# A decoder layer on eight cores: the bias of the last LayerNorm moved from DVE to GpSimd

## The edit

DVE's step `x = x + b2` is taken out; GpSimd waits for DVE's product with `g2`, adds `b2`, and the store waits for GpSimd. On GpSimd the add of tile c stands after the reciprocal deviation of tile c + 1.

```diff
             def store(bi, c):
                 t0 = BLOCKS[bi][0] + 128 * c
                 rows = TILES[bi][c]
-                sp.wait_ge(dve_done, at("dve", "ln2", bi, c))
+                sp.wait_ge(pool_done, at("pool", "out", bi, c))
                 sp.dma_start(out=o_y[t0:t0 + rows, :], in_=tile_strm(bi, c)[0:rows, :]).then_inc(out_y[c], 16)
...
             for c in range(4):
                 rstd("ln1", 0, c)
+            def ln2_bias(bi, c):
+
+                p = TILES[bi][c]
+                x = tile_strm(bi, c)[0:p, :]
+                g.wait_ge(dve_done, at("dve", "ln2", bi, c))
+                if (bi, c) == (0, 0):
+                    g.wait_ge(ld_ln2, 48)
+                pool(g.tensor_tensor(out=x, in0=x, in1=b2[0:p, :], op=ALU.add).then_inc(pool_done, 1))
+                pool.mark("out", bi, c)
+
+            def ln2(bi):
+                last = len(TILES[bi]) - 1
+                rstd("ln2", bi, 0)
+                for c in range(last + 1):
+                    if c < last:
+                        rstd("ln2", bi, c + 1)
+                    ln2_bias(bi, c)
             for bi in range(4):
                 if bi:
-                    for c in range(4):
-                        rstd("ln2", bi - 1, c)
+                    ln2(bi - 1)
                 if bi < 3:
                     for c in range(len(TILES[bi + 1])):
                         rstd("ln1", bi + 1, c)
                     load_p(bi + 1)
-            for c in range(5):
-                rstd("ln2", 3, c)
+            ln2(3)
...
                     tt(x, x, g2[0:p, :], ALU.mult)
-                    yield
-                    tt(x, x, b2[0:p, :], ALU.add)
                     dve.mark("ln2", bi, c)
                     yield
```

## The program it belongs to

```python
def layer_norm(x, g, b):
    mu = jnp.mean(xf, axis=-1, keepdims=True)
    ...
    return (xc * lax.rsqrt(var + LN_EPS) * g.astype(jnp.float32) + b.astype(jnp.float32)).astype(x.dtype)
...
x1 = layer_norm(DN_ALPHA * x + mix, ln1_g, ln1_b)
ff = jnp.square(jax.nn.relu(x1 @ w_up + b_up)) @ w_down + b_down
ple = jax.nn.sigmoid(x1 @ w_ple_gate + b_ple_gate) * (p @ w_ple)
x2 = layer_norm(DN_ALPHA * x1 + ff + ple, ln2_g, ln2_b)
```

## Where the time went without the edit

| | before |
|---|---|
| time, median of 3 runs | 1237.06 us (1232.73 to 1309.15) |
| profiled execution: its time | 1234.33 us |
| profiled execution: span of the slowest core (core 4) | 1232.8 us |
| spans of the eight cores | 1221.7 to 1232.8 us |
| mean granted TensorE clock, by core | 0.896 to 0.902 |
| PE busy | 979.1 us (79%) |
| DVE busy | 747.0 us (61%) |
| ACT busy | 289.5 us (23%) |
| POOL (GpSimd) busy | 114.8 us (9%) |
| chain that ended last, by engine | PE 57%, DVE 29%, issue 6%, ACT 3%, DMA 2% |

### One profiled run, no edit

One profiled execution on the slowest core, in us unless ns is written; L12 is line 12 of the kernel. 1 busy time (PEld: TensorE's weight loads), 2 busy tenths in 40 slices (PEclk: granted clock), 3 DMA queues, 4 the chain that ended last, 5 costly groups with the idle time before them and its releaser, 6 DMA issues.

```text
span 1232.8 us, 17843 instructions; the slowest of 8 cores (1221.7 to 1232.8 us)
## 1 busy us (share of the span) xinstructions
PE 979.1 (79%) x5729; PEld 494.4 (40%) x5729; DVE 747.0 (61%) x1152; ACT 289.5 (23%) x440; POOL 114.8 (9%) x158
## 2 busy tenths in 40 slices
PE   1489607684335999986599999999999999999992
PEld 0144304352213455543244444344443444775440
DVE  6767885375541644437547846876477874761348
ACT  0242212434211423210142013300133001441010
POOL 5003410000000030002000001010010100100003
PEclk9789857796555999989699999999999999999996
DMA  9960099000061489948443335823357233444211
GB/s 165 161 78 2 1 137 103 19 1 18 8 95 27 86 122 123 125 93 172 142 148 104 105 101 161 249 94 120 112 164 248 64 112 108 145 164 137 69 60 71
DMA packets 97658, 129.89 MB, mean 105 GB/s; under 512 B 7008, under 2 KB 87776, under 8 KB 97056
## 3 DMA queue, kind: packets, MB, share of 16 engines
q1 hardware_dynamic: 80032, 91.97, 23.9%
q0 software_dynamic: 17536, 36.78, 22.5%
HBM read 154.64 MB, written 25.54 MB: 146 GB/s over the span
## 4 chain that ended last, share of the span: by engine, by line
PE 57%; DVE 29%; issue 6%; ACT 3%; DMA 2%; SPq 1%; DVEq 1%; another core or an unknown queue 1%; POOL 0%; ACTq 0%; POOLq 0%
PE psa L1288 35%; PE psb L1288 21%; DVE strm L517 4%; DVE k L517 4%; DVE hid L517 3%; DVE lst L543 2%; DVE strm L527 1%; DMA ring<-sc_w_up 1%; DVE strm L523 1%; DVE dd L523 1%; DVE vg L517 1%; DVE vst L543 1%; DVE Hp L517 1%; DVE vb L517 1%; DVE k L737 1%
## 5 line engine op out<-in xcount | busy, mean ns | idle before, releaser
L1288 PE MATMUL psa<-x1T,ring 128*128 128x512 bf16 (+1 forms) x1280 | 231.2, 339 | 9.0 <-ACT rl L1075 5.2
L1288 PE MATMUL psb<-ring,hid 128*128 128x512 bf16 x1024 | 229.4, 379 | 0.0
L1288 PEld LDWEIGHTS psa<-x1T,ring 128*128 128x128 bf16 x1280 | 121.0, 98 | 118.7 <-issue 25.2
L1288 PEld LDWEIGHTS psb<-ring,hid 128*128 128x128 bf16 x1024 | 99.3, 98 | 118.6 <-issue 1.7
L517 DVE TENSOR_TENSOR hid<-rl 128x512 bf16<-128x512 f32 (+1 forms) x160 | 94.2, 589 | 71.3 <-ACT rl L1075 60.9
L1075 ACT ACTIVATE rl<-psa,cst 128x512 f32<-128x512 f32 (+1 forms) x160 | 96.8, 605 | 147.5 <-PE psa L1288 97.0
L1075 ACT ACTIVATE sig<-psa,bhalf 128x512 f32<-128x512 f32 (+1 forms) x100 | 60.5, 605 | 146.3 <-PE psa L1288 133.6
L1075 ACT ACTIVATE pgt<-pgt 128x512 f32<-128x512 f32 (+1 forms) x34 | 21.4, 629 | 310.0 <-DVE pgt L517 310.0
L527 DVE SCALAR_TENSOR_TENSOR mgt<-sig,psa 128x512 f32<-128x512 f32 (+1 forms) x65 | 38.0, 584 | 67.8 <-PE psa L1288 56.6
L517 DVE TENSOR_TENSOR pgt<-psa,bpg 128x512 f32<-128x512 f32 (+1 forms) x34 | 23.5, 691 | 89.8 <-PE psa L1288 89.0
L1288 PE MATMUL psa<-xJ,Wub 128*128 128x512 bf16 (+1 forms) x160 | 42.2, 432 | 42.9 <-DMA xJ<-xT 28.7
(11 more groups left out here) (188 smaller groups left out, 1185.3 us busy)
## 6 DMA issues: line engine op xcount, KB each, us to landing
ring<-sc_w_up SPq DMA_DIRECT2D x128, 256.0 KB, 4.1
ring<-sc_w_down SPq DMA_DIRECT2D x128, 256.0 KB, 3.6
sc_w_up<-w_up POOLq DMA_DIRECT2D x8, 1024.0 KB, 52.0
sc_w_down<-w_down POOLq DMA_DIRECT2D x16, 512.0 KB, 60.2
strm<-x_tok SPq DMA_DIRECT2D x16, 512.0 KB, 12.8
o_y<-strm SPq DMA_DIRECT2D x16, 512.0 KB, 3.5
xJ<-xT POOLq DMA_DIRECT2D x3, 1024.0 KB, 29.7
Wgb<-w_in POOLq DMA_DIRECT2D x2, 1024.0 KB, 13.4
```

The lines of the kernel that those rows point to most:

```text
L1288: return t.matmul(out, lhsT=lhsT, rhs=rhs, start=start, stop=stop, **kw)
```

## Forecast, written ahead of the run

DVE was taken to set the pace in the up-projections of blocks 1 to 3 and to work alone in the tail, the store behind it. From 1237 us, 7 us and 3 us came off: 1227 us, range 1219 to 1240.

## On the chip

Slower: a run takes 0.69% more time than it did.

The changed kernel took 1243.46 us (median of 8 runs; the kernel before 1234.2 us in its 8 runs). The ratio of the comparable runs is 1.0069, 95% interval 1.0054 to 1.0085: 0.7% slower, about 8.5 us. The forecast was 1227 us, 10 us less than the 1237 us that it started from. One of the 8 runs of each kernel fell in a slower state, in which half of the cores have a lower clock (1380.71 and 1309.15 us); the ratio leaves it out. The mean granted TensorE clock of the cores is the same in both profiled executions (0.897 to 0.902 now, 0.896 to 0.902 before).

The account below looks back on a forecast made before the run.

Parts of the forecast that it names:

- In the middle DVE paces TensorE; taking four steps per block away brings about 7 us.: Up-projections of blocks 1 to 3: DVE-paced turns cost 0.40 us over TensorE's pace, up to 9.6 us; 7 us counted.
- GpSimd yields to DVE.: GpSimd beside a working DVE: its one-column power takes 1.53 us instead of 0.57 us, so GpSimd is the one that waits.
- An add takes about 2 us on GpSimd.: GpSimd's 1024-column add: at least 0.9 us from a memset of 4096 columns in 3.6 us, estimated 2 us with two inputs.
- The tail loses 6.6 us on DVE and gets 4 us back: 3 us gained.: After the last matmul: DVE loses five adds of 1.33 us, GpSimd's last two adds give back about 4 us; net 3 us.
- The strongest way to the other side: both engines hinder each other, stores and then weight loads come late, 1250 us.: Long f32 operations: adds of 6 us or more delay stores, then weight loads, some 5 us per block; slower had 5%.

## Looking back

### Why the prediction was wrong

**The main cause.** GpSimd's add holds up DVE. While the 2.3 to 2.9 us add reads SBUF, DVE's squarings (one after each relu, with two inputs in SBUF; each frees a buffer for ScalarE) and its `tensor_scalar` don't proceed: a squaring of 0.69 us took 1.87 us and ended 0.54 us behind the add. The squarings grew by 16.4 us and `tensor_scalar` by 5.1 us, as much as the 20.8 us of adds taken from DVE. With memsets of about the add's length in its place, which write SBUF and read nothing, and every wait kept, the squarings had their old length and the kernel took 1227.4 us, 0.7% less than before, where the change took 0.7% more. So the add's reading costs about 1.4%, some 17 us, and 16.0 us of it show in the three up-projections (4.3 + 4.3 + 7.4 us). With the add cut to one column, so that its length is gone too, the kernel took 1223.1 us, 1.0% less than before.

**"In the middle DVE paces TensorE; taking four steps per block away brings about 7 us."** The gain was there, and larger: with the one-column add the up-projections of blocks 1 to 3 came out 2.7 + 3.8 + 2.5 = 9.0 us shorter than before. What failed is that the hold was put at nothing here: with the full add they came out 1.8 + 0.8 + 5.4 = 8.0 us longer, so the full add took 17.0 us. It costs more than the busy times say (DVE is busy only 2.4 us more), since a 1.33 us step that could run in its own turn is replaced by waits inside the squarings that release ScalarE and TensorE: TensorE's wait for ScalarE rose from 5.2 to 15.0 us. In block 3, where each turn has two squarings, two 0.43 us squarings with their gap went from 0.97 to 2.93 us.

**"GpSimd yields to DVE."** This is the step that failed. The sum has no term for what GpSimd's adds do to DVE, neither in the up-projections nor in the tail, and this reading is the only ground given for that. It was read from GpSimd's one-column power, 0.57 us "with DVE waiting" and 1.53 us beside a working DVE. But DVE was not waiting beside the 0.57 us: it ran an add with one input in PSUM and then statistics. Beside the 1.53 us it ran a product of two SBUF tiles:

```profile
1204.76 0.69 DVE L517 TENSOR_TENSOR strm<-psb,strm 128x512 f32<-128x512 f32 x1
1205.25 0.57 POOL L491 TENSOR_TENSOR lrs<-lrs,mhalf 128x1 f32<-128x1 f32 x1
...
1207.58 1.23 DVE L517 TENSOR_TENSOR strm<-strm,bg 128x1024 f32<-128x1024 f32 x1
1207.71 1.53 POOL L491 TENSOR_TENSOR lrs<-lrs,mhalf 128x1 f32<-128x1 f32 x1
```

So what counts is which DVE instruction stands beside it, and these rows show one direction only, a GpSimd instruction that begins second and waits. An add that begins first holds DVE as well. The trace of before has a hint of that direction in its first microseconds on core 4:

```profile
3.22 11.85 DVE L523 TENSOR_SCALAR dd<-cst 128x16 f32<-128x16 f32 x1 [3.22 <-DMA cst<-cst]
15.18 0.17 DVE L523 TENSOR_SCALAR dd<-dd 128x16 f32<-128x16 f32 x1
```

A `tensor_scalar` of 16 columns took 11.85 us and the next 0.17 us. In the same stretch GpSimd issued loads and ran its memsets, the last of which ends at 15.10 us; the long `tensor_scalar` ends at 15.07 us. On all eight cores it ends at 15.07 to 15.09 us, and in the kernel with memsets in the add's place one core starts it at 4.07 us and still ends it at 15.09 us. That fits a DVE that is stopped by GpSimd, though no run shows it to be the cause: the row spans several instructions of GpSimd, where the holds measured above end with one.

The Trainium skill states this direction too. Its page "SBUF — State Buffer", section "Who interferes with whom": "A DVE instruction with two SBUF inputs contends with a GpSimd instruction that reads SBUF", and not with one that only writes; by the same section `tensor_scalar` can run in a two-port mode, in which it contends with GpSimd, and whichever issues first keeps the shared ports for its whole instruction. The traces agree in all three: with memsets in the add's place the squarings kept their 0.69 us; `tensor_scalar` was still held (1.57 us instead of 0.81 us); and cutting the add into four pieces shortened the hold (a squaring of 0.93 us instead of 1.87 us) and brought the time to that of before, ratio 0.9998. In which mode `tensor_scalar` ran, no trace shows.

**"An add takes about 2 us on GpSimd."** An estimate from a memset. It took 2.33 us with DVE out of the way and 2.6 to 2.9 us behind a squaring. The Trainium skill's page "GPSIMD Engine Reference", section "3.1 Elementwise — side-by-side cycle accounting", gives 4497 ns for 2048 f32 columns; by half of that, an estimate of 2.25 us, the trace nearly agrees. The size was a minor error.

**"The tail loses 6.6 us on DVE and gets 4 us back: 3 us gained."** It lost 1.1 us in the traces, and 2.0 us (0.16%) in time when only the tail was changed. Up to the issue of the last store only 0.4 us were gained: beside the two serial adds of 2.33 us, which the sum has at 2 us each, it lacks the holds on `tensor_scalar` (1.27 to 1.31 us instead of 0.81 us on three tiles, 2.68 us on the last). With the adds GpSimd paces the tail: its add and the next tile's reciprocal deviation take 4.6 us per tile, where DVE's steps had taken 5.5 us. The other part lies behind the last store and the sum has no term for it: the end of the kernel moved from 2.4 to 3.9 us after that store's issue, since GpSimd's closing instruction ends 3.8 us after its last add, 1.6 us later than SyncE's wait for the store.

**"The strongest way to the other side: both engines hinder each other, stores and then weight loads come late, 1250 us."** Its first half is what happened. The second did not: in the up-projections TensorE's added waits are for ScalarE, released by DVE, and not for weight loads. Nor were the stores much later: on core 4 the four of block 1's up-projection were issued 10.2, 18.7, 27.2 and 32.9 us after the first reciprocal deviation, before 9.3, 18.8, 28.2 and 34.2 us. The hindrance was kept for a far case of 6 us adds, while an add of 2.3 to 2.9 us is enough to turn the sum.

### What to carry to other kernels

Moving elementwise work from DVE to GpSimd is worth only what DVE does not need of SBUF meanwhile: lay GpSimd's reads beside DVE instructions with a PSUM input or statistics (0.69 us beside an add as without one), or expect each two-SBUF-input instruction and each `tensor_scalar` that starts behind it to wait for the end of the GpSimd instruction. Count the hold at the instruction it hits; if that one releases the pacing engine, the loss is larger than the busy time moved. Before predicting, look in the trace for instructions whose duration differs from their siblings', and see what kind of instruction the other engine ran beside each. And where GpSimd gets an instruction just ahead of the last store, add what its closing costs behind it (here 1.5 us).

### What the runs showed of the hardware that was not expected

- GpSimd's f32 add of 1024 columns: 2.33 us alone, on 128 rows and on 16 alike; 1.21 to 1.23 us on DVE.
- Behind GpSimd's two-input add a held DVE squaring of 512 columns ended 0.54 us after the add; memsets of the same tile leave it at 0.69 us, but hold `tensor_scalar` (0.81 to 1.57 us).
- The hold lasts to the end of one GpSimd instruction and not longer: with pieces of 256 columns the squaring took 0.93 us instead of 1.87 us.
- GpSimd's closing `DRAIN` ended 3.8 us after its last instruction in all six kernels, and was the last thing to end in those whose last store waits for GpSimd.
